# Attention's P transposed by DMAs instead of TensorE, with P times V ahead of the scores and the convolution's taps as an item of their own

### What is the reference?

```python
gb, gc, h, z_c, q, k, v, z_a, gate_c, gate_a = split(x @ w_in)
# convolution branch (1024 channels), three taps over u
u = gc * h
conv = w0 * u[t-2] + w1 * u[t-1] + w2 * u[t]
y_c = silu(z_c) * gb * conv
# attention branch: 16 heads, 4 KV heads, window 128, blocks of 128 queries x 256 keys
s = q @ k.T / 8 - slope * delta            # masked to the window
m = max(max(s), sink)
p = exp(s - m)
denom = sum(p) + exp(sink - m)
y_a = silu(z_a) * ((p / denom) @ v)
# merge and output
merged = sigmoid(gate_c) * (y_c @ w_conv_out) + sigmoid(gate_a) * (y_a @ w_attn_out)
y = layer_norm(ALPHA * x + merged @ w_out)
```

### What does the change do?

P is transposed by a DMA from SyncE, one per unit, out of Pn (now two buffers) into one of three PT buffers; the transposes on TensorE, the PSUM bank and ScalarE's copy are gone. A unit now has one insertion, after pass 0 and, in the first four cuts, after pass 2, in the order n, pv, s. The taps are an item (ct) after pass 2; what is left of ce follows pass 3. Weights of ring loads 12 to 39 come in quarters, each held back by a count of passes done. The copies of the caches to the outputs (ks, vs) are issued behind the last unit's transpose. The caches' and the sample queries' places in YC are moved, and the identity matrix is gone.

```diff
-                k = g // 2
-                if g % 2 == 0:
-                    w += [("n", unit(k - 1))] if unit(k - 1) else []
-                    w += [("s", unit(k))] if unit(k) else []
-                    w += [("pv", unit(k - 3))] if unit(k - 3) else []
-                else:
-                    w += [("pt", unit(k - 1))] if unit(k - 1) else []
-                g += 1
-    assert (g // 2) - 3 >= nu
+                if part == 0 or part == 2 and n < 4:
+                    w += [("n", unit(g - 1)), ("pt", unit(g - 1))] if unit(g - 1) else []
+                    w += [("pv", unit(g - 3))] if unit(g - 3) else []
+                    w += [("s", unit(g))] if unit(g) else []
+                    g += 1
+                if part == 2:
+                    w += [("ct", c, n)]
+    assert g - 3 >= nu
...
-        Pn = SCR[:, 2080:2592].bitcast(BF16).rearrange("p (i s) -> p i s", i=4)
-        PTs = [SCR[:, 2592 + 512 * i:3104 + 512 * i].bitcast(BF16).rearrange("p (a b s) -> p a b s", a=2, b=2) for i in range(2)]
+        PTs = [b_.rearrange("p (c s) -> p c s", c=8) for b_ in (SCR[:, 2592:3104].bitcast(BF16), SCR[:, 3104:3616].bitcast(BF16), PT2[:, :])]
+        def Pn(u):
+            odd = YC[:, 15232:16256] if UN[u] < 8 else TABS[:, :]
+            return (odd if UN[u] % 2 else SCR[:, 2080:2592].bitcast(BF16)).rearrange("p (i s) -> p i s", i=4)
...
 def prog_pe(e):
-                elif kind == "pt":
-                    u = it[1]
-                    b = take(BPT, (a_pt, o_))
-                    e.wait_ge(d_id, 48)
-                    e.wait_ge(v_n, 4 * ORD[("n", u)])
-                    for half in range(2):
-                        for blk in range(1 if u[0] == 0 else 0, 2):
-                            for ri in range(2):
-                                c0 = ((half * 2 + blk) * 2 + ri) * 128
-                                ins = e.transpose(bankb(b)[:, c0:c0 + 128], Pn[:, half * 2 + ri, blk * 128:(blk + 1) * 128], identb[:])
-                    ins.then_inc(p_pt, 1)
                 elif kind == "pv":
-                    P = PTs[UN[u] % 2]
-                    e.wait_ge(a_pt, ORD[("pt", u)])
+                    P = PTs[UN[u] % 3].rearrange("p (a r b) s -> p a b r s", a=2, r=2)
+                    e.wait_ge(d_pt[UN[u] % 3], 16 * (UN[u] // 3 + 1))
...
 def prog_act(e):
-                elif kind == "pt":
-                    u = it[1]
-                    P = PTs[UN[u] % 2]
-                    e.wait_ge(p_pt, o_)
-                    if o_ > 2:
-                        e.wait_ge(p_pv, o_ - 2)
-                    src = bankb(BPT).rearrange("p (a b s) -> p a b s", a=2, b=2)
-                    b0 = 1 if u[0] == 0 else 0
-                    e.activation(out=P[:, :, b0:2, :], in_=src[:, :, b0:2, :], func=AF.Copy, bias=0.0, scale=1.0).then_inc(a_pt, 1)
...
 def prog_dve(e):
@@ n
-                    if o_ > 1:
-                        e.wait_ge(p_pt, o_ - 1)
+                    if o_ > 2:
+                        e.wait_ge(d_pt[(UN[u] - 2) % 3], 16 * ((UN[u] - 2) // 3 + 1))
@@ the three taps, now under ct instead of ce
...
 def prog_pool(e):
-            for i in range(8, R_WO + 4):
+            for i in range(8, 12):
+                ring_load(i)
+            for q in range(28 * 4):
+                i, quarter = 12 + q // 4, q % 4
+                if quarter == 0:
+                    _, s, val = RINGLOADS[i - NRING]
+                    e.wait_ge(s, val)
+                e.wait_ge(p_c, 20 * (q // 16 + 1) + (q % 16) * 20 // 16)
+                e.dma_start(out=RING[:, i % NRING, quarter * 512:(quarter + 1) * 512],
+                            in_=w_d[RINGLOADS[i][0]][:, quarter * 512:(quarter + 1) * 512]).then_inc(d_w[i % NRING], 16)
+            for i in range(40, R_WO + 4):
...
 def prog_sp(e):
-            e.wait_ge(a_pv, 8)
+            def transpose(u):
+                k = UN[u]
+                e.wait_ge(v_n, 4 * (k + 1))
+                if k >= 3:
+                    e.wait_ge(p_pv, k - 2)
+                e.dma_start_transpose(out=PTs[k % 3], in_=Pn(u).rearrange("p i s -> p (i s)")).then_inc(d_pt[k % 3], 16)
+            for u in UNITS:
+                transpose(u)
             e.dma_start(out=ks_d[:, :, :], in_=ck_d[:, DS:WIN, :]).then_inc(d_keep, 16)
             e.dma_start(out=vs_d[:, :, :], in_=cv_d[:, DS:WIN, :]).then_inc(d_keep, 16)
```

More of the change, by code:

```diff
@@ L117, in build_nc @@
     b_d = din("lnb", [128, D])
-    id_d = din("ident", [128, 128])
     dp_d = din("dprompt", [128, 256])
@@ L131, in build_nc @@
     ORD = ordinals(WORK)
+    UN = {u: i for i, u in enumerate(UNITS)}
     with ExitStack() as es:
@@ L144, in build_nc @@
         RING = sb("RING", [128, NRING, 2048], BF16)
-        identb = sb("identb", [128, 128], BF16)
         negd = sb("negd", [128, 256], BF16)
+        PT2 = sb("PT2", [128, 1024], BF16)
         TABS = sb("TABS", [128, 1024], BF16)
@@ L165, in build_nc @@
         kout = YC[:, 16384:17408].bitcast(F32).rearrange("p (j t) -> p j t", j=2)
[L166 to L169, removed]
+        kcT = YC[:, 4352:8448].rearrange("p (j s t) -> p j s t", j=2, s=NSEQ)
+        vc = YC[:, 8704:12800].rearrange("p (s e) -> p s e", s=NSEQ)
+        qs = YC[:, 13056:14080].rearrange("p (j s r t) -> p j s r t", j=2, s=NSEQ, r=4)
+        qsf = YC[:, 13056:14080].rearrange("p (j c) -> p j c", j=2)
         kT = KV[:, 0:2 * NTOK].rearrange("p (j t) -> p j t", j=2)
@@ L229, in slot @@
             return RING[:, i % NRING, :].rearrange("p (k j) -> p k j", k=16)
-        d_qs = sem("d_qs"); d_const = sem("d_const"); d_id = sem("d_id")
+        d_qs = sem("d_qs"); d_const = sem("d_const"); d_tab = sem("d_tab")
         d_xq = [[sem("d_xq%d_%d" % (n, q)) for q in range(4)] for n in range(2)]
@@ L244, in build_nc @@
         p_e = sem("p_e")
-        p_s = sem("p_s"); p_pt = sem("p_pt"); p_pv = sem("p_pv")
+        p_s = sem("p_s"); d_pt = [sem("d_pt%d" % i) for i in range(3)]; p_pv = sem("p_pv")
         a_k = sem("a_k"); a_v = sem("a_v"); a_q = sem("a_q"); v_q = sem("v_q"); v_ko = sem("v_ko"); v_vo = sem("v_vo")
         v_neg = sem("v_neg"); v_qs = sem("v_qs")
-        v_sk = sem("v_sk"); v_t = sem("v_t"); a_e = sem("a_e"); v_rd = sem("v_rd"); v_n = sem("v_n"); a_pt = sem("a_pt"); a_pv = sem("a_pv")
+        v_sk = sem("v_sk"); v_t = sem("v_t"); a_e = sem("a_e"); v_rd = sem("v_rd"); v_n = sem("v_n"); a_pv = sem("a_pv")
         a_cg = sem("a_cg"); v_cc = sem("v_cc"); v_cu = sem("v_cu"); a_cz = sem("a_cz"); v_t1 = sem("v_t1"); v_s1 = sem("v_s1"); v_s2 = sem("v_s2")
@@ L266, in build_nc @@
         R_CONV, R_Z, R_D, R_WO = 4, 36, (44, 92), 140
+        QUARTERED = range(12, 40)
         def ring_ready(e, i):
-            e.wait_ge(d_w[i % NRING], 16 * (i // NRING + 1))
+            e.wait_ge(d_w[i % NRING], 16 * sum(4 if k in QUARTERED else 1 for k in range(i % NRING, i + 1, NRING)))
         QV, q_cnt = {}, [0, 0]
@@ L277, in build_nc @@
                 QV[it] = (k_, q_cnt[k_])
-        UN = {u: i for i, u in enumerate(UNITS)}
         XB, r_ = {}, 0
@@ L287, in build_nc @@
                 r_ += 4
-        BS, BPT, BPV = (4, 5), 6, 7
+        BS, BPV = (4, 5), 7
         def unit_lo(u):
@@ L428, in prog_pe @@
                                     c0 = si * 128 + sl * 32
-                                    ins = e.matmul(bank(b)[hs, c0:c0 + 32], lhsT=vc[:, 4 * (2 * h_ + si) + sl, g * 64:(g + 1) * 64], rhs=P[:, half, 0, c0:c0 + 32],
+                                    ins = e.matmul(bank(b)[hs, c0:c0 + 32], lhsT=vc[:, 4 * (2 * h_ + si) + sl, g * 64:(g + 1) * 64], rhs=P[:, half, 0, si, 32 * sl:32 * sl + 32],
                                                    start=False, stop=si == 1 and sl == 3, tile_position=(0, half * 64))
@@ L627, in prog_dve @@
                         e.tensor_scalar(out=nsnks[:], in0=nsnks[:], scalar1=-1.0, scalar2=None, op0=ALU.mult).then_inc(v_neg, 1)
-                        e.wait_ge(v_neg, 2)
-                        e.wait_ge(d_id, 48)
+                        e.memset(Pn(UNITS[0]), 0.0).then_inc(v_neg, 1)
+                        e.wait_ge(p_q, 8 * NCUT)
+                        e.wait_ge(d_ko, 16)
+                        e.memset(Pn(UNITS[1]), 0.0).then_inc(v_neg, 1)
+                        e.wait_ge(v_neg, 4)
+                        e.wait_ge(d_tab, 32)
                     if o_ > 2:
@@ L651, in prog_dve @@
                     e.wait_ge(v_rd, o_)
-                    if o_ > 1:
-                        e.wait_ge(p_pt, o_ - 1)
+                    if o_ > 2:
+                        e.wait_ge(d_pt[(UN[u] - 2) % 3], 16 * ((UN[u] - 2) // 3 + 1))
                     for i in range(4):
-                        e.tensor_scalar(out=Pn[:, i, lo:256], in0=tbuf[k][:, i, lo:256], scalar1=rden[:, k, i:i + 1], scalar2=None,
+                        e.tensor_scalar(out=Pn(u)[:, i, lo:256], in0=tbuf[k][:, i, lo:256], scalar1=rden[:, k, i:i + 1], scalar2=None,
                                         op0=ALU.mult).then_inc(v_n, 1)
@@ L676, in prog_dve @@
```

(28 more changed lines are left out.)

### What does the profiler show before the change?

One profiled execution on the slowest core, in us unless ns is written; L12 is line 12 of the kernel. 1 busy time (PEld: TensorE's weight loads), 2 busy tenths in 40 slices (PEclk: granted clock), 3 DMA queues, 4 the chain that ended last, 5 costly groups with the idle time before them and its releaser, 6 DMA issues.

```text
span 1837.7 us, 29485 instructions; the slowest of 8 cores (1835.2 to 1837.7 us)
## 1 busy us (share of the span) xinstructions
PE 1797.2 (98%) x10384; PEld 943.7 (51%) x10384; DVE 717.9 (39%) x1854; ACT 450.3 (25%) x1124; POOL 164.4 (9%) x191
## 2 busy tenths in 40 slices
PE   5999999999999999999999999999999999999997
PEld 2466654554545545555444444455555556544443
DVE  0000376766766764444212212122222222236666
ACT  0111254555545542111111111111111111004321
POOL 3000000000000000000000000000000000004432
PEclk9999999999999999999999999999999999999999
DMA  9940626302303302322345544447444444476733
GB/s 148 170 72 1 95 40 103 47 8 41 47 1 47 47 2 47 50 35 35 58 70 83 84 75 69 76 75 113 70 69 70 69 69 70 109 155 196 229 126 115
DMA packets 41276, 141.76 MB, mean 77 GB/s; under 512 B 5872, under 2 KB 9456, under 8 KB 38128
## 3 DMA queue, kind: packets, MB, share of 16 engines
q0 software_dynamic: 27440, 97.36, 33.9%
q1 hardware_dynamic: 13696, 42.51, 8.0%
HBM read 218.72 MB, written 22.42 MB: 131 GB/s over the span
## 4 chain that ended last, share of the span: by engine, by line
PE 90%; DVE 3%; issue 3%; ACT 2%; DMA 1%; DVEq 0%; POOL 0%; ACTq 0%; POOLq 0%
PE ps L453 26%; PE ps L442 20%; PE ps L348 14%; PE ps L461 13%; PE ps L481 13%; PE ps L358 2%; ACT SCR L512 2%; DMA RING<-w 1%; DVE SCR L655 1%; PE ps L402 1%; PE ps L415 1%; PE ps L320 1%; PE ps L375 1%; DVE SCR L700 0%; DVE SCR L640 0%
## 5 line engine op out<-in xcount | busy, mean ns | idle before, releaser
L442 PE MATMUL ps<-XT,RING 128*128 128x512 bf16 (+2 forms) x2560 | 494.2, 347 | 0.0
L453 PE MATMUL ps<-XT,RING 128*128 128x512 bf16 (+2 forms) x2560 | 483.7, 347 | 0.0
L453 PEld LDWEIGHTS ps<-XT,RING 128*128 128x128 bf16 x2560 | 250.5, 98 | 220.1
L442 PEld LDWEIGHTS ps<-XT,RING 128*128 128x128 bf16 x2560 | 241.8, 98 | 208.9 <-issue 11.9
L720 DVE SCALAR_TENSOR_TENSOR SCR<-SCR,ps 128x512 f32<-128x512 f32 (+2 forms) x80 | 48.6, 608 | 481.4 <-PE ps L461 481.4
L781 POOL DMA_DIRECT2D RING<-w x140 | 74.6, 540 | 1267.5 <-PE ps L442 544.5
L512 ACT ACTIVATE SCR<-SCR,nm 128x257 f32<-128x257 f32 (+1 forms) x272 | 134.1, 495 | 169.1 <-DVE nm L640 158.8
L348 PE MATMUL ps<-XT,RING 128*128 128x512 bf16 (+2 forms) x768 | 147.2, 354 | 20.0 <-DMA RING<-w 14.0
L570 ACT ACTIVATE SCR<-ps 128x512 f32<-128x512 f32 (+2 forms) x80 | 42.7, 534 | 426.1 <-PE ps L453 426.1
L461 PE MATMUL ps<-YC,RING 128*128 128x512 bf16 (+2 forms) x640 | 130.7, 347 | 0.0
L461 PE MATMUL ps<-QA,RING 128*128 128x512 bf16 (+2 forms) x640 | 130.7, 347 | 0.0
(11 more groups left out here) (125 smaller groups left out, 1371.8 us busy)
## 6 DMA issues: line engine op xcount, KB each, us to landing
RING<-w POOLq DMA_DIRECT2D x140, 512.0 KB, 7.0
y<-RING SPq DMA_DIRECT2D x16, 1024.0 KB, 4.6
XT<-x SPq DMA_DIRECT2D x18, 512.0 KB, 6.9
XT<-xt POOLq DMA_DIRECT2D x8, 512.0 KB, 24.1
YC<-w POOLq DMA_DIRECT2D x8, 512.0 KB, 43.1
YC<-x SPq DMA_DIRECT2D x16, 256.0 KB, 6.9
QA<-x SPq DMA_DIRECT2D x16, 256.0 KB, 7.0
XT<-wo POOLq DMA_DIRECT2D x2, 2048.0 KB, 28.7
```

Source lines behind the costliest of these rows:

```text
L442: ins = e.matmul(bank(b)[:, 0:w], lhsT=slot(i)[:, kc, :], rhs=xcut(n)[:, kc, :], start=kc == 0, stop=kc == 15)
L453: ins = e.matmul(bank(b)[:, 0:w], lhsT=slot(i)[:, kc, :], rhs=xcut(n)[:, kc, :], start=kc == 0, stop=kc == 15)
```

### What were the times without the change?

| | before |
|---|---|
| measured time, median of 3 | 1839.15 us (1838.52 to 1839.39) |
| the profiled execution | 1839.2 us, its span 1837.7 us on the slowest core |
| PE busy | 1797.2 us (98%) |
| VectorE (DVE) busy | 717.9 us (39%) |
| ScalarE (ACT) busy | 450.3 us (25%) |
| GpSimd (POOL) busy | 164.4 us (9%) |
| granted TensorE clock, each core | 0.998 |
| DMA moved | 141.76 MB, mean 77 GB/s |

### What was predicted before the run?

TensorE was taken to set the pace in the convolution stage. From 1839.2 us, 38.6 us for transposes and their waits came off and 2 us was kept back, giving 1802.6 us; predicted 1802 us, range 1795 to 1820 us.

### Faster or slower?

Change in run time: -1.4%.

The changed kernel takes 1814.22 us (median), against 1838.84 us for the kernel before: a ratio of 0.9861, 95% interval 0.9845 to 0.9876. That is 1.4% faster, clear of the noise and short of 2%. One execution, in which the cores of one die ran at a lower granted clock, is left out of the comparison. The forecast was 1802 us, within 1795 to 1820 us.

The account below looks back on a forecast made before the run.

Parts of the forecast that it names:

- 0.45 us a unit: TensorE, convolution stage: the eight transposes of a full unit cost 0.45 us and go away, 29.7 us over all units.
- The waits around the transposes: TensorE's waits of 5.3 us for the normalised P and 3.6 us for ScalarE's copies before P times V disappear.
- taps as an item of their own: VectorE: the taps use time in which it waits for pass 3, so they are off the path; no cost counted.
- P times V before the scores: TensorE's insertion: swapping the two changes order, not number; priced at zero, give or take 0.05 us a unit, 3 us.
- That fits.: DMA transpose of 256 KB: lands in about 6.9 us, within about two unit periods of 7.7 us, with small throughput room.
- the term kept back as 2 us: Allowance of 2 us added for the 384- and 256-column cuts, whose periods are shorter for the DMA transpose.
- Quarters of weights stay off the path: Weight loads in quarters are read a whole channel block after issue, so they cost nothing.
- The rival of the forecast,: DMA queue: each transpose takes 10 us, 68 need 680 us, the kernel ends near 1970 us; chance of slower 0.09.

### Why was the prediction right on the time, and where its sum missed?

**The main cause of the gain of 24.6 us** (1838.84 to 1814.22 us) is that TensorE, which sets the pace of the convolution stage, no longer transposes P. The forecast took 0.45 us a unit from the timeline, 29.7 us in all. With the transposes put back on TensorE and the rest of the change kept, the kernel took 1828.04 us; with DMA transposes, and four weight loads held back so that nothing stalled, it took 1799.66 us: 28.4 us. Right. One stall on a late DMA transpose takes 14.6 us of the saving back.

**The waits around the transposes.** TensorE waited 5.3 us for the normalised P and 3.6 us for ScalarE, and the forecast took both as gone. With the transposes on TensorE, now of two units back instead of one, and the rest of the change kept, the kernel was 11.1 us under the kernel before (1828.04 against 1839.11 us), and the trace has none of these waits. Right in size, and some 2 us more than counted; 0.7 us of that is a third wait of the same kind before P times V. The reason given was not needed: the forecast expected ScalarE to be on time because it lost the copy of the transposed P, but this run has that copy (68 times, 67.8 us) and no wait, and the wait before was for another copy, that of an earlier P times V out of its PSUM bank. So the waits went by the new list of work and not by the move to the DMA. Which part of the list does it, the order and distance of the insertions or VectorE's taps as an item of their own, was not separated.

**P times V before the scores.** Priced at zero; the insertion takes 0.67 us against 0.66 us before. Right. The taps as an item of their own sit on VectorE (40% busy) and no wait of TensorE in the changed kernel names them; they were not tried alone.

**The step that failed: "That fits."** The forecast let a transpose land after about 6.9 us, the median of another load of 256 KB, saw room of two unit periods (one attention unit every 7.7 us), and kept 2 us back for the short cuts. The room was there, 16 us for the first transpose, and the short cuts never waited. But the landing time was wrong for the first transpose of all: it was issued at 210.5 us, beside the V cache's load and four weight loads, and landed 29.6 us later. TensorE stood still for 13.9 us, and the next two passes began at the granted clock of 0.50 and took 9.40 us instead of 7.08 us. With the four weight loads held back until the first P times V was done, the transpose landed after 11.4 us, TensorE waited for no transpose, and the kernel took 1799.66 us, 14.6 us less. So the term kept back as 2 us measured 14.6 us. The steps from the kernel before are 1839.1 - 28.4 - 11.1 + 14.6 = 1814.2 us; this sum closes by construction, since each term is a difference of two measured times. With the V cache's load held back as well, the first transpose landed after 3.2 us, but the burst now met the fourth transpose, which landed after 19.9 us; TensorE waited 6.1 us for it, and the kernel took 1806.66 us. That the time stayed in the range of 1795 to 1820 us was luck: no term of the forecast stood for such a stall, and with the later weight loads issued whole and unspaced there were six of them on the slowest core, and the kernel took 1860.16 us.

A median says little of a transfer that happens once in a crowd. The Trainium skill, in "Advanced Engine Details and Errata", section "X-Bar Transpose (TRN2)", says that transpose DMAs are as fast as regular ones. The trace agrees for a quiet neighbourhood: group medians of 3.1 to 4.0 us for 256 KB, beside 3.1 us for a weight quarter of 128 KB and 7.0 us for ordinary loads of 256 KB on the same queue. Beside bursts of loads it took 10.4 to 29.6 us. The Trainium skill, in "DMA: Bandwidth & Descriptors", section "Queues, rings and completion order", says that each DMA engine takes turns, packet by packet, between the queues that have work. The trace agrees so far: the transpose stood on SyncE's queue and the loads on GpSimd's, and the separate queue did not shield it, as it landed after 29.6 us. With how many packets of others a transpose takes turns was not measured.

**"Quarters of weights stay off the path"** was true of the weights and missed what the quarters are for. With the loads whole again and unspaced the kernel took 1860.16 us in its one execution, slower than before the change: four of them go out within 7 us in a channel block, the transpose beside them took 25.6 us, and on the slowest core TensorE waited 4.2 to 11.8 us in each of six blocks. So without the spaced quarters the forecast gain of 37 us was a loss of 21 us.

**The rival of the forecast,** that every transpose holds its queue for 10 us and the kernel ends near 1970 us, had no support: on the profiled core 67 of 68 landed without TensorE waiting. The real danger was in bursts and not in throughput.

### What carries over to other kernels?

When work moves from an engine to the DMA queues, look at what else is issued in the periods around each transfer, and not at a median landing time: a transfer with a short deadline shares the DMA engines with every load that has a long one. Loads with slack, such as weights a whole block ahead, should be cut up and spread, or held back until the tight transfer's consumer is done; and moving a burst only pays if no other tight transfer stands at its new place. On the engine that sets the pace, each small insertion costs the time from its start to the next big instruction's start, and that reading held here to 1.3 us in 29.7.

### What did the runs show of the hardware that was not expected?

- A DMA transpose of 128x1024 bf16 within SBUF lands after 3.2 us in a quiet stretch, at its first use too. Beside four weight loads of 512 KB it took 10.4 us in one place and 25.6 us in another, and beside these and a cache load of 1 MB 19.9 and 29.6 us, so the bytes under way do not settle it alone. In the last stretch of the 29.6 us the mean rate falls to 26 GB/s with the DMA engines counted fully busy; why was not shown.
- While a transpose was late, SyncE's issue was slow as well: the next DMA_TRANSPOSE on its queue took 12.16 us to issue instead of 1.22 us.
- After 13.9 us without work TensorE's granted clock was 0.50, and it took the next two passes at 2.3 us more than their usual time.
- The same stall differed from core to core: 13.9 us on one, 8.4 to 11.4 us on five, 1.1 and 2.3 us on two others, which spread the spans from 1801.7 to 1812.8 us; with the loads held back they were 1794.8 to 1797.4 us.
